# Hybrid decoder layer on 8 cores: other PSUM banks and other orders of all engines in the first two tiles, and ten matmuls on zeros at the start

## What was changed

Job 5 of the first tile goes to bank 6 (`st_ps`) in place of bank 2, jobs 1 and 2 of the second tile to banks 2 and 4, and the second tile's 1/rms is spread in bank 3. The waits of TensorE follow the banks. GpSimd makes the first tile's forget gates and the low half of the recurrence gates' weights, which VectorE made. The lists of TensorE, ScalarE and VectorE for the second tile are written out, in another order, and that of the first tile is changed. The state is cleared first, and TensorE runs ten matmuls of 128x256 on it, in float32, into bank 7 (`sm`), where the sums of the gates are begun anew later. The core of the diff (indentation cut):

```diff
...
         kt_ps, st_ps, sm = ps[:, 5, :], ps[:, 6, :], ps[:, 7, :]
-        bc_ps = st_ps[:, 0:TS]
-        other_bank = {3: kt_ps, JOBS + 1: ri_ps[0], JOBS + 2: ri_ps[1]}
+        other_bank = {3: kt_ps, V_JOB + 1: st_ps, JOBS + 1: unit[2], JOBS + 2: ri_ps[1]}
+        def bc_ps(t):
+            return (ri_ps[0] if t == 1 else st_ps)[:, 0:TS]
+
         gate_ps = sm[:, 272:304].rearrange("p (c n) -> p c n", c=NCH)
...
 
+    def first_forget_gates():
+        pool.wait_ge(sem("z_inverse"), 2)
+        log1p(*(z[:, gate_cols] for z in (log_z, log_s, log_t, log_o)))
+        link(nc.gpsimd.tensor_scalar(lf[:], gs[:, :, NG:], 0.0, None, ALU.min))
+        link(nc.gpsimd.tensor_tensor(lf[:], lf[:], log_o[:, gate_cols].rearrange("p (c h) -> p c h", c=NCH), ALU.subtract))
+        nc.gpsimd.tensor_scalar(lf[:], lf[:], valid[:, 0, 0:1], None, ALU.mult).then_inc(sem("lf_made"), 1)
+
     decay_rates()
...
     nc.gpsimd.tensor_copy(gate_hi[:], gate_raw[:]).then_inc(sem("gate_w_split"), 1)
+    pool.wait_ge(sem("gate_w_split"), 1)
+    nc.gpsimd.tensor_tensor(gate_lo[:], gate_raw[:], gate_hi[:].bitcast(F32), ALU.subtract).then_inc(sem("gate_w_split"), 1)
+    pool.wait_ge(sem("valid_in"), 32)
     for t in range(NT):
         high_of_xc(t, 0)
+        if t == 0:
+            first_forget_gates()
         high_of_xc(t, 1)
...
     def bank_of(n):
-        if n in (JOBS + 1, JOBS + 2):
-            pe.wait_ge(sem("ri_taken"), n - JOBS + 2)
+        if n == V_JOB + 1:
+            pe.wait_ge(sem("rstd_copied"), 1)
+        elif n == JOBS + 1:
+            pe.wait_ge(sem("proj_taken"), 3)
+        elif n == JOBS + 2:
+            pe.wait_ge(sem("ri_taken"), NG)
         elif n > 3:
...
             pe.wait_ge(sem("state_made"), 2 * t - 2)
+        if t == 1:
+            pe.wait_ge(sem("ri_taken"), NG - 1)
         for c in range(NCH):
-            ins = nc.tensor.matmul(bc_ps[:, c * P:(c + 1) * P], ones, diag_at[:, c, :], start=True, stop=True)
+            ins = nc.tensor.matmul(bc_ps(t)[:, c * P:(c + 1) * P], ones, diag_at[:, c, :], start=True, stop=True)
         ins.then_inc(sem("bc_mm"), 1)
...
         pe.wait_ge(sem("xc_split"), n + 1)
-        if t == 1:
-            pe.wait_ge(sem("proj_taken"), JOBS + 2 + g % 2)
+        if t == 1 and g == 0:
+            pe.wait_ge(sem("rstd_copied"), 2)
+        if t == 1 and g == 1:
+            pe.wait_ge(sem("proj_taken"), JOBS + 3)
         xh, xl = xc_hi[:, g // 2, g % 2, :], xc_lo[:, g // 2, g % 2, :]
...
 
+    pe.wait_ge(sem("state_clear"), 1)
+    zeros = state[:].rearrange("p h e -> p (h e)")
+    for _ in range(10):
+        nc.tensor.matmul(sm[:, 0:TS], zeros[:, 0:P], zeros[:, P:P + TS], start=True, stop=True)
     first_features(0, "x")
...
     job(1, 2)
-    for t in range(1, NT):
+    state_terms(0, 0)
+    job(1, 3)
+    decay_sums(1)
+    state_terms(0, 1)
+    recurrence_gates(1, 0)
+    recurrence_gates(1, 1)
+    largest_to_rows(1)
+    job(1, 4)
+    recurrence_gates(1, 2)
+    recurrence_gates(1, 3)
+    spread_stabiliser(1)
+    job(1, 5)
+    keys_to_tokens(1, 0)
+    job(2, 0)
+    spread_rstd(2)
+    gate_sums(2)
+    keys_to_tokens(1, 1)
+    for t in range(2, NT):
         own = t == OWN
-        if t > 1:
+        if t > 2:
             job(t, 0)
-            state_terms(t - 1, 0)
-            gates_to_tokens(t)
-            job(t, 1)
-            job(t, 2)
-        else:
-            state_terms(0, 0)
-            job(1, 3)
+        state_terms(t - 1, 0)
+        gates_to_tokens(t)
+        job(t, 1)
+        job(t, 2)
         decay_sums(t)
...
         recurrence_gates(t, 1)
-        if t > 1:
-            job(t, 3)
+        job(t, 3)
         if own:
...
             nc.scalar.activation(rstd_bc[:, t % 2, 0:HIST], rstd_bc[:, (t - 1) % 2, TS:XW], ACT.Copy)
-        nc.scalar.activation(rstd_bc[:, t % 2, HIST:], bc_ps, ACT.Copy).then_inc(sem("rstd_copied"), 1)
+        nc.scalar.activation(rstd_bc[:, t % 2, HIST:], bc_ps(t), ACT.Copy).then_inc(sem("rstd_copied"), 1)
 
...
         act.wait_ge(sem("fa_made"), t + 1)
+        if t == 1:
+            act.wait_ge(sem("lf_made"), 1)
         nc.scalar.activation(log_z[:, gate_cols], fa[:].rearrange("p c h -> p (c h)"), ACT.Exp, scale=-1.0).then_inc(sem("fz_made"), 1)
...
     high_of_w(8)
+    first_tap(0, 0)
+    first_tap(0, 1)
+    gate_exp(0)
     high_of_w(9)
-    first_tap(0, 0)
     high_of_w(10)
-    gate_exp(0)
     high_of_w(11)
-    first_tap(0, 1)
+    high_of_x(1)
     first_tap(0, 2)
-    high_of_x(1)
     recurrence(0, 0)
...
     copy_keys(0, 1)
-    for t in range(1, NT):
+    first_tap(1, 0)
+    gate_exp(1)
+    square_tokens(2)
+    high_of_x(2)
+    first_tap(1, 1)
+    first_tap(1, 2)
+    recurrence(1, 0)
+    recurrence(1, 1)
+    first_tap(1, 3)
+    tanh_of_k(1, 0)
+    recurrence(1, 2)
+    recurrence(1, 3)
+    tanh_of_k(1, 1)
+    root_of_x(2)
+    input_roots(1, 0)
+    input_roots(1, 1)
+    copy_keys(1, 0)
+    decay_exps(1)
+    copy_rstd(2)
+    copy_gates(2)
+    copy_keys(1, 1)
+    for t in range(2, NT):
         own = t == OWN
...
         dve.wait_ge(sem("gate_tr"), t + 1)
+        if t == 1:
+            dve.wait_ge(sem("lf_made"), 1)
         link(nc.vector.tensor_copy(g_lo[:], gate_ps[:, :, 8:16]))
...
 
-    def inverse_of_z(cols):
-
-        dve.wait_ge(sem("lam_exp"), 1)
+    def inverse_of_z(cols, made):
+
+        dve.wait_ge(sem(made), 1)
         link(nc.vector.tensor_scalar(log_t[:, cols], log_z[:, cols], 2.0, None, ALU.add))
...
             dve.wait_ge(sem("st_mm"), 2 * t - 2)
-        src = unit[n % 3].rearrange("p (h e) -> p h e", h=NG)
+        src = bank_at(n).rearrange("p (h e) -> p h e", h=NG)
         dst = vk[:, t % 2, c, :, 0:HD]
...
     pre = par[:, PAR["pre_mix"]:PAR["pre_mix"] + KT].unsqueeze(2).broadcast_to([P, KT, 8])
+    nc.vector.memset(state[:], 0.0).then_inc(sem("state_clear"), 1)
     nc.vector.memset(eps_col[:], EPS).then_inc(sem("eps_made"), 1)
     link(nc.vector.memset(xbuf[:, :, :, TS:], 0.0))
-    link(nc.vector.memset(state[:], 0.0))
+    dve.wait_ge(sem("state_clear"), 1)
     dve.wait_ge(sem("par_in"), 16)
...
     link(nc.vector.tensor_scalar(half_ib[:], par[:, PAR["i_b"]:PAR["i_b"] + NG], 0.5, None, ALU.mult))
-    inverse_of_z(lam_cols)
+    inverse_of_z(lam_cols, "lam_exp")
     def first_low(i):
...
     convolve(0, 0)
+    convolve(0, 1)
     dve.wait_ge(sem("valid_in"), 32)
     gate_values(0)
-    dve.wait_ge(sem("gate_w_split"), 1)
-    nc.vector.tensor_tensor(gate_lo[:], gate_raw[:], gate_hi[:].bitcast(F32), ALU.subtract).then_inc(sem("gate_w_split"), 1)
+    low_of(8)
     taps(0, 0)
-    convolve(0, 1)
-    low_of(8)
-    convolve(0, 2)
+    inverse_of_z(gate_cols, "fz_made")
     low_of(9)
     low_of_xc(0, 0)
+    convolve(0, 2)
     low_of(10)
-    forget_gates(0)
     taps(0, 1)
     low_of(11)
+    low_of_x(1)
     low_of_xc(0, 1)
-    low_of_x(1)
     convolve(0, 3)
...
     weighted_values(0, 1)
-    for t in range(1, NT):
+    convolve(1, 0)
+    gate_values(1)
+    recurrence(0, 0)
+    forget_gates(1)
+    state_update(0, 0)
+    taps(1, 0)
+    convolve(1, 1)
+    convolve(1, 2)
+    low_of_xc(1, 0)
+    taps(1, 1)
+    token_weights(1)
+    state_update(0, 1)
+    recurrence(0, 1)
+    low_of_xc(1, 1)
+    convolve(1, 3)
+    stabiliser(1)
+    taps(1, 2)
+    low_of_x(2)
+    gated_input(1, 0)
+    k_silu(1, 0)
+    taps(1, 3)
+    gated_input(1, 1)
+    k_silu(1, 1)
+    inverse_rms(2)
+    key_weights(1)
+    weighted_values(1, 0)
+    recurrence(1, 0)
+    recurrence(1, 1)
+    weighted_values(1, 1)
+    for t in range(2, NT):
         own = t == OWN
         convolve(t, 0)
-        if t == 1:
-            recurrence(0, 0)
-            recurrence(0, 1)
         gate_values(t)
...
         taps(t, 0)
```

## The program it belongs to

```python
u = rmsnorm(x, pre_mix_gain)
rg_x, rg_gate, q, k, v, o, i, f = split(u @ w_in)            # 1024 -> 512 * 6 + 4 + 4
xc = conv4(rg_x)
r = sigmoid(blockdiag(xc, gate_r_w) + gate_r_b); ig = sigmoid(blockdiag(xc, gate_i_w) + gate_i_b)
log_a = -8 * r * softplus(-lambda)
h[t] = exp(log_a)[t] * h[t-1] + (sqrt(-expm1(2 * log_a)) * (ig * xc))[t]
y_rg = rmsnorm(h * gelu(rg_gate))
q, k = silu(conv4(q, k)); log_i = i + b_i; log_f = log_sigmoid(f + b_f)
h_ml = mlstm_chunkwise(q, k, v, log_i, log_f)                # 4 heads of 128; state 128x128 + normaliser
y_ml = rmsnorm(sigmoid(o) * h_ml)
x = x + rmsnorm(concat(y_rg, y_ml) @ w_out)
x = x + rmsnorm(relu(rmsnorm(x) @ w_up) ** 2 @ w_down)
```

## Where the time went without the edit

| | before |
|---|---|
| time, median of 3 runs (range) | 633.01 us (632.85 to 633.86) |
| time of the profiled execution | 632.68 us |
| its span, slowest core (all cores) | 630.8 us (628.4 to 630.8) |
| mean granted TensorE clock, by core | 0.986 to 0.992; the slowest core has 0.986 |
| TensorE busy, share of the span | 604.8 us, 96% |
| VectorE / ScalarE / GpSimd busy | 475.1 us, 75% / 354.0 us, 56% / 18.6 us, 3% |
| first matmul of the slowest core | 9.87 us |

### One profiled run, no edit

One profiled execution on the slowest core, in us unless ns is written; L12 is line 12 of the kernel. 1 busy time (PEld: TensorE's weight loads), 2 busy tenths in 40 slices (PEclk: granted clock), 3 DMA queues, 4 the chain that ended last, 5 costly groups with the idle time before them and its releaser, 6 DMA issues.

```text
span 630.8 us, 10649 instructions; the slowest of 8 cores (628.4 to 630.8 us)
## 1 busy us (share of the span) xinstructions
PE 604.8 (96%) x3903; PEld 539.8 (86%) x3903; DVE 475.1 (75%) x1079; ACT 354.0 (56%) x657; POOL 18.6 (3%) x42
## 2 busy tenths in 40 slices
PE   3979989999999999999999999999899999999995
PEld 3969978998999989989989979877788888888884
DVE  4699797697695887876976989889976656665554
ACT  5678467366474583573652876675455544455432
POOL 3001000000000000000000000000000000000000
PEclk9989978999999999999999999999999999999998
DMA  8953011210110210110015212385565555555511
GB/s 220 333 176 129 7 67 69 68 57 14 68 69 1 68 69 0 68 69 1 2 60 176 72 64 69 112 256 203 165 216 183 200 199 187 179 175 196 200 68 67
DMA packets 18635, 72.54 MB, mean 115 GB/s; under 512 B 2580, under 2 KB 2580, under 8 KB 16536
## 3 DMA queue, kind: packets, MB, share of 16 engines
q1 hardware_dynamic: 18584, 71.87, 34.3%
HBM read 70.81 MB, written 1.05 MB: 114 GB/s over the span
## 4 chain that ended last, share of the span: by engine, by line
PE 84%; DVE 7%; DMA 4%; ACT 2%; issue 2%; SPq 1%; DVEq 0%; ACTq 0%
PE ps L466 62%; PE ps L778 9%; PE ps L779 4%; DMA wv_raw<-w_in 2%; PE ps L585 2%; PE ps L656 2%; DMA wx_raw<-w_in 2%; PE ps L642 1%; DVE xc L1420 1%; DVE dn_lo L1755 1%; ACT on_junk L1164 1%; PE ps L572 0%; DVE wout_lo L1367 0%; PE ps L766 0%; SPq L350 0%
## 5 line engine op out<-in xcount | busy, mean ns | idle before, releaser
L778 PE MATMUL ps<-v_hl,up_hi 128*128 128x512 f32 x240 | 85.7, 397 | 0.0
L1226 ACT ACTIVATE up_hi<-late_raw 128x1024 fp32r<-128x1024 f32 x32 | 34.0, 1061 | 68.4 <-PE ps L466 66.8
L779 PE MATMUL ps<-v_hl,up_lo 128*128 128x256 f32 x240 | 67.3, 280 | 0.0
L466 PE MATMUL ps<-x_hi,wx_hi 128*128 128x256 f32 x224 | 64.0, 286 | 0.0
L466 PE MATMUL ps<-x_hi,wk_hi 128*128 128x256 f32 x224 | 63.0, 281 | 0.0
L466 PE MATMUL ps<-x_lo,wx_hi 128*128 128x256 f32 x224 | 62.9, 281 | 0.0
L466 PE MATMUL ps<-x_lo,wk_hi 128*128 128x256 f32 x224 | 62.9, 281 | 0.0
L466 PE MATMUL ps<-x_hi,wx_lo 128*128 128x256 f32 x224 | 62.7, 280 | 0.0
L466 PE MATMUL ps<-x_hi,wk_lo 128*128 128x256 f32 x224 | 62.6, 280 | 0.0
L466 PE MATMUL ps<-wv_hi,x_hi 128*128 128x512 f32 x128 | 52.9, 413 | 3.7 <-DVE xbuf L1403 3.7
L1776 DVE TENSOR_TENSOR ff_lo<-ff_sq,ff_hi 128x256 fp32r<-128x256 f32 x32 | 13.6, 425 | 55.4 <-ACT ff_hi L1248 55.3
(11 more groups left out here) (322 smaller groups left out, 1687.7 us busy)
## 6 DMA issues: line engine op xcount, KB each, us to landing
late_raw<-w_up SPq DMA_DIRECT2D x32, 512.0 KB, 3.6
late_raw<-w_down SPq DMA_DIRECT2D x32, 512.0 KB, 4.5
x_tok<-xt SPq DMA_DIRECT2D x8, 1024.0 KB, 5.7
x_raw<-xw SPq DMA_DIRECT2D x7, 1040.0 KB, 5.7
late_raw<-w_in SPq DMA_DIRECT2D x9, 512.0 KB, 3.5
late_raw<-w_out SPq DMA_DIRECT2D x8, 512.0 KB, 5.0
wx_raw<-w_in SPq DMA_DIRECT2D x4, 512.0 KB, 9.0
wk_raw<-w_in SPq DMA_DIRECT2D x4, 512.0 KB, 10.9
```

The lines of the kernel that those rows point to most:

```text
L466: ins = nc.tensor.matmul(out_, w, x, start=(start and z == 0), stop=(stop and z == len(pairs) - 1))
L778: nc.tensor.matmul(bank, up_hi[f % RING][:, c, :], v_hl[:, c, :], start=(c == 0), stop=False)
L779: ins = nc.tensor.matmul(bank[:, 0:TS], up_lo[f % RING][:, c, :], v_hl[:, c, 0:TS], start=False, stop=(c == KT - 1))
L1226: nc.scalar.activation(up_hi[f % RING][:], raw_slot(i)[:].rearrange("p (k n) -> p k n", n=P), ACT.Copy).then_inc(sem("up_high"), 1)
```

## Forecast, written ahead of the run

TensorE, busy for 96% of the span, was taken to bound the kernel. Idle time 6.4 us, slow clock 6.3 us and the start about 1 us made 13.7 us (619.3 us); less 3.2 us, 622.5 us, range 618 to 629 us.

## Measured

Change in run time: +0.33%.

| | before | after |
|---|---|---|
| time, median of 7 runs each (range) | 633.33 us (632.85 to 633.86) | 635.51 us (634.74 to 636.06) |
| ratio, 95% interval | | 1.0033 (1.0022 to 1.0045) |
| time of the profiled execution | 632.68 us | 634.92 us |
| its span, slowest core (all cores) | 630.8 us (628.4 to 630.8) | 633.1 us (631.6 to 633.1) |
| mean granted TensorE clock, by core | 0.986 to 0.992 | 0.988 to 0.991 |

The kernel became slower by 0.33%, 2.2 us. TensorE is busy for 6.2 us longer, but the ten matmuls on zeros alone are 7.2 us of it (from 1.44 to 8.62 us), so its busy time says nothing of the change. The slowest core is core 2 in both profiles.

What follows compares the result with a forecast made beforehand.

Steps and rivals of the forecast that it cites:

- The start: From 10 to 12 us, real matmuls start at full speed after ten matmuls on zeros: about 1 us gained.
- The waits of 3.7, 1.4 and 0.8 us: TensorE's idle time for a bank at 37 to 40 us, then second-tile forget gates and a bank; all would go.
- 2.7 us of idle time and 4.7 us of clock: Forecast gain at 80 to 100 us: idle 2.2 + 0.5 us, slow clock 0.8 and 3.9 us.
- three losses there are on the path that sets the end, since every later tile follows without a gap: TensorE's first 100 us: idle time 6.4 us, lowered clock 6.3 us, slow start about 1 us, all shortening the kernel.
- The discount of 3.2 us for VectorE: Taken off the gain: TensorE meets splits of v's later parts, with stalls of 1 to 2 us and perhaps slower clock.
- Moving the forget gates and the low half of the gate weights to GpSimd takes perhaps 4 us from it: Relief of perhaps 4 us for VectorE, busy 8.9 to 9.7 of every 10 us in the stretch concerned.
- The strongest way to the other side: First forget gates late on GpSimd: 3 us wait, 10 us half clock, second tile gains nothing; about 637 us, slower 0.05.

## Review

### Why the prediction was wrong

The prediction gave 622.5 us, with 618 to 629 us as the range, and measured were 635.51 us against 633.33 us before: slower by 0.33%, where faster was forecast with a chance of 0.90.

The main cause of what was measured has two halves. At the end of the second tile VectorE, not TensorE, decides when the work goes on. The change took waits from TensorE and brought VectorE forward by only 0.6 us in that tile, so the 7.6 us that TensorE wins there are given back at a value that it needs from VectorE, the weighted values (`vk`): it waits 4.5 us for them and then works 5.6 us at half clock, which costs 2.8 us, 7.3 us together. That leaves the second tile's gain at nothing. It is so without the first tile's new lists too: with those as before, 7.6 us were won and 7.3 us given back in the same two places. What makes the kernel slower is the first tile: its new lists cost 4.2 us, as the change without them took 631.30 us, 2.2 us less than the kernel before (633.45 us beside it). TensorE comes late to the end of that tile, VectorE waits for it there (2.95 us against 0.85 us before), and has made up only 0.6 of the 2.8 us when TensorE next needs it. Of the 4.2 us, 2.4 us are the forget gates on GpSimd (with them alone on VectorE again the kernel took 633.11 us). The other 1.8 us, the low half of the gate weights on GpSimd and the new orders, were not taken apart, so that part of the cause stays open.

Point by point:

- The start was forecast to gain about 1 us. It did: 19 matmuls run from 10 to 12 us where there were 10, and TensorE reached the first tile's gate sums (the first small matmuls of a tile) 1.1 us earlier in the median of the cores. No run took the ten matmuls on zeros away alone, and the first real matmul also starts 0.4 us earlier, so how much of this is theirs is not shown. The page "TensorE: Matmul & The Clock Gate" of the Trainium skill, Part 1, says that the engine starts throttled and that activity releases it; the trace agrees, since the first real matmuls follow each other in 0.12 us after the ten on zeros, and in 0.21 us without them. The records of the granted clock read full there in both kernels; 0.21 us is also the spacing of such matmuls after the change at 120 us, where they read half.
- The waits of 3.7, 1.4 and 0.8 us were forecast to go, and they went: from 80 to 100 us TensorE has no idle time and the full clock, which was put at 2.7 us of idle time and 4.7 us of clock; the second tile became 7.6 us shorter in the median of the cores. This was right as a reading of TensorE, and it failed as a forecast of time. The 3.7 us in the first tile brought nothing either: with the other bank in place and the first tile's lists as before, TensorE waited 2.9 us at the same matmuls for VectorE's split of the weights of v, and the stretch from the gate sums of the first tile to those of the second was 44.5 us against 44.1 us.
- The step that failed is "three losses there are on the path that sets the end, since every later tile follows without a gap". They were on TensorE's row, and TensorE's row alone was not the path. That every later tile followed without a gap was true only as long as TensorE was no earlier: in the kernel before VectorE finished `vk` at 114.9 us and TensorE wanted it at 117.1 us, a margin of 2.2 us, where 7.6 us were to be gained. The margin itself was won and lost again: in the slowest core TensorE began the second tile's gate sums 2.8 us later than before (72.3 against 69.5 us) and came out of the wait 0.1 us later (117.2 against 117.1 us), and the 5.6 us at half clock behind the wait took 2.8 us back. That VectorE was busy for 9.4 and 9.7 of 10 us from 80 to 100 us was put down to the split of the weights of v; these splits end before 51 us, and there its list of the second tile fills it.
- The discount of 3.2 us for VectorE was the mis-sized term, and it was given for stalls in the first tile. The wait and the half clock at the third tile alone are worth 6.6 us: with the second half of `vk` made ahead of the four scans of the recurrence, and nothing else changed, the kernel took 628.95 us. In the kernel before the same edit was worth nothing (633.66 against 633.42 us), so these 6.6 us are lead that the change makes and loses. With TensorE's first job of the third tile put back to where it stood the wait only moved to an earlier value of VectorE, 3.9 us long, and the kernel took 633.88 us.
- "Moving the forget gates and the low half of the gate weights to GpSimd takes perhaps 4 us from it": VectorE's busy time over the whole kernel fell by 0.8 us. In the first tile it waited 2.09 us for GpSimd's copy of the convolved features, which stood behind the forget gates, and a copy of 128x8 took 2.39 us on it while GpSimd made the low half of the weights (1.01 us before). Its next large piece, the second low half of the convolved features, began at 52.58 us against 51.12 us before.
- The strongest way to the other side named the forget gates on GpSimd, 3 us of wait and 10 us at half clock, with no gain in the second tile: 637 us. The wait was 2.9 us, the half clock 3.4 us on some cores and 6.8 us on others, and the gain of the second tile was indeed nothing. Its price for the gates was too high (undone alone they gave back 2.4 us), and it had no reason for the second tile's gaining nothing, which is the wait for the weighted values; the rest of the first tile's cost was not in it. Its time is 1.5 us too high, so that the figures came near is in part luck, and its chance of 0.05 was too low.

With both repairs, the forget gates on VectorE and the second half of `vk` ahead of the scans, the kernel took 626.49 us, 7.0 us under the kernel before: a change of this kind could reach the forecast range, this one didn't.

### What to carry to other kernels

A wait that a change takes from the busiest engine is worth at most the margin at the next place where that engine needs something from another, less what a slow clock behind the new wait costs. Look these places up in the trace (when is the value ready, when is it wanted) and compare the margin with the lead, before adding waits and slow clock to a sum; here the margin was 2.2 us, the lead 7.6 us, and the half clock behind the new wait took 2.8 us.

Here a chain of small dependent steps was better kept on the engine with the shorter steps, though it was the busy one, as its end was wanted soon: the same forget gates took 11.4 us on GpSimd (20 steps) and 3.1 us on VectorE (15 steps, among them two that VectorE makes in both kernels). And a wait seen in a trace is not its own price: the wait of 4.5 us stood unchanged in kernels of 635.5, 633.1 and 631.3 us, while taking it away gave 6.6 us.

### What the runs showed of the hardware

GpSimd and VectorE held each other up. The two pairs in the changed kernel, GpSimd's row first:

```profile
30.57 2.75 POOL L466 TENSOR_TENSOR gate_lo<-gate_raw,gate_hi 128x1024 fp32r<-128x1024 f32 x1
...
47.77 2.78 POOL L435 TENSOR_TENSOR log_o<-log_o,log_s 128x8 f32<-128x8 f32 x1
```

```profile
30.96 2.39 DVE L1461 COPY xbuf<-xbuf 128x8 f32<-128x8 f32 x1
...
48.18 2.32 DVE L1439 TENSOR_TENSOR x_lo<-x_raw,x_hi 128x2080 fp32r<-128x2080 f32 x1
```

A copy of eight columns, 0.16 us elsewhere in the same trace, ended at 33.35 us, 0.03 us after GpSimd's subtraction (33.32 us). A multiplication of eight columns on GpSimd, where the other steps of its chain took 0.20 to 0.65 us, ended at 50.55 us, 0.05 us after VectorE's subtraction of 2080 columns (50.50 us). In the kernel before the copy took 1.01 us and ended at 31.27 us, 0.03 us after GpSimd's cast of 1024 columns (31.24 us). Cores 0 and 5 show the same two pairs after the change, with 2.75 and 2.79 us on GpSimd and 2.39 us for the copy. The page "SBUF — State Buffer" of the Trainium skill, "Who interferes with whom", says that copies in a two-port mode, and VectorE instructions with two inputs in SBUF against GpSimd's reads, contend for a pair of ports which one of the two holds for a whole instruction; both pairs agree, with the ends 0.03 and 0.05 us apart, though GpSimd's record of the second starts 0.41 us ahead of VectorE's, so the trace does not show which of the two took the ports first. No run took this apart: how much of the 2.9 us at L619 this one multiplication makes (some 2.3 us, as an estimate from its 2.78 us against the usual 0.5 us) is argued from the trace, not shown.

The granted clock fell to half only after TensorE had been idle for a while, and stayed there after TensorE had come back: in the slowest core of the changed kernel TensorE was idle from 112.7 to 117.2 us, the records show half clock from 116.0 to 122.8 us, and the eight matmuls of L678, which took 1.06 us at full clock with the weighted values made first, took 2.06 us. The same length of wait for the forget gates (2.9 us) was followed by 3.4 us at half clock on five cores and by 6.8 us on two.
